# New instruction orders in the token mixer of a two-layer streaming encoder, and the low half of the output projection's input moved from GpSimd to VectorE

## The edit

All four lists of the mixer get a new order. The eight steps `sl:0` to `sl:7` go from GpSimd's list to VectorE's; their operation and their waits stay the same. On ScalarE the step `kn` (a logarithm and an exponential) is added to the steps that load the Ln/Exp table when another is in; in the new order `silu:0` stands ahead of it, which needs the Silu table. In the diff, lists are cut to the stretches that the prediction speaks of.

```diff
 PE_WORK
...
-part:9:0 part:9:1 btok:2 part:9:2 oB:0 part:9:3 Y:2:2 Y:0:2 Z:0:2 Y:1:2 sB:2 Z:2:2 sB:3
-part:10:0 sA:2 sA:3 Y:2:4 part:10:1 Z:1:2 Y:0:4 kt:0 part:10:2 Y:1:4 Z:0:4 part:10:3 Z:2:4
+part:9:0 part:9:1 part:9:2 btok:2 oB:0 Y:2:2 Y:0:2 Z:0:2 sB:2 part:9:3 Y:1:2 sB:3 Z:2:2
+part:10:0 sA:2 sA:3 Z:1:2 part:10:1 part:10:2 Y:2:4 part:10:3 Y:0:4 kt:0 Y:1:4 Z:0:4 Z:2:4
...
-proj:1:5 proj:1:6 proj:0:7 proj:1:7 Su:2
+proj:1:5 proj:1:6 proj:0:7 Su:2 proj:1:7
 ACT_WORK
...
-silu:2 silu:3 eD:1 hi:8:0 hi:8:1 tap:0 pTv:0 btv:0 eD:2 pTv:1 hi:9:0 btv:1 hi:9:1 kn lm:1 lm:2 lm:0
-hi:10:0 hi:10:1 btv:2 tap:1 tap:4 oBv:0 silu:0 silu:1
+eD:1 ex:1 silu:2 hi:7:1 silu:3 hi:8:0 pTv:0 tap:0 eD:2 btv:0 silu:0 hi:8:1 pTv:1 hi:9:0 hi:9:1 kn lm:1 lm:2 lm:0
+hi:10:0 btv:1 btv:2 tap:1 oBv:0 hi:10:1 silu:1
...
-sh:2 osq:2 ktv:1 sh:3 rno:2 sh:4 sh:5 sh:6 hx ktv:2 sh:7
+osq:2 sh:2 ktv:1 sh:3 rno:2 sh:4 sh:5 hx sh:6 ktv:2 sh:7
 DVE_WORK
...
-lo:9:0 lo:9:1 out:7 U:1 out:8 U:0 U:2 W:1 W:2 W:0 lo:10:0 y:2:2 y:0:2
+lo:9:0 out:7 lo:9:1 out:8 U:1 W:1 U:0 U:2 W:2 W:0 lo:10:0 y:2:2 y:0:2
...
-oq:2 cg:1 gg:1 zg:1 og:2 zg:2 lx Suv:1 res:0 Suv:2
+gg:0 cg:1 Rv:2 oq:2 gg:1 og:1 zg:1 sl:2 sl:3 og:2 zg:2 sl:4 sl:5 sl:6 sl:7 lx Suv:1 res:0 Suv:2
 POOL_WORK
...
-sl:0 sl:1 store:r2 sl:2 sl:3 sl:4 sl:5 sl:6 sl:7 store:g1 store:btok store:lc store:r1 store:g2
+store:r2 store:g1 store:btok store:lc store:r1 store:g2
...
-                    elif kind == "sl":                       # GpSimd
-                        me.do(pool.tensor_tensor(o_lo[:, LO_SLOT[k], :], tmp[:, k, 0:T], o_hi[:, k, :].bitcast(F32),
-                                                 ALU.subtract), "o_lo_done")
...
-                    elif kind in ("rstd", "gx", "ed", "eD", "lm", "rno", "ex", "crn") and table != LN_EXP:
+                    elif kind in ("rstd", "gx", "ed", "eD", "lm", "kn", "rno", "ex", "crn") and table != LN_EXP:
                         act.preload_act_table_set(LN_EXP)
...
+                    elif kind == "sl":                       # VectorE
+                        k = SPLIT_ORDER[t]
+                        dve.wait_ge(*S("o_hi_done", t + 1))
+                        if t < 2:
+                            wait_filled(dve, ("vn", 0))
+                            wait_filled(dve, ("Su", 0))
+                        me.do(V.tensor_tensor(o_lo[:, LO_SLOT[k], :], tmp[:, k, 0:T], o_hi[:, k, :].bitcast(F32),
+                                              ALU.subtract), "o_lo_done")
```

More of the change, by code:

```diff
@@ L94 @@
 PE_WORK = work("""
[L95 to L104, removed]
@@ L105 @@
-proj:1:1 on:2 proj:0:2 Su:1 proj:1:2 proj:0:3 proj:1:3 proj:1:4 proj:0:4 proj:0:5 proj:0:6 proj:1:5 proj:1:6 proj:0:7
-proj:1:7 Su:2
+part:0:0 part:0:1 bkc stat part:0:2 part:0:3 part:1:0 part:1:1 part:1:2 part:1:3 sA:0 tail part:3:0 sB:0 part:3:1 ba
+part:3:2 part:3:3 sA:1 part:4:0 sB:1 part:4:1 part:4:2 part:4:3 part:5:0 dcol part:5:1 part:5:2 D:1 part:5:3 D:0
+part:6:0 part:6:1 btok:0 part:6:2 part:6:3 pT:0 part:7:0 part:7:1 pT:1 D:2 part:7:2 part:7:3 G:2 G:1 part:8:0 btok:1
+G:0 part:8:1 part:8:2 part:8:3 part:9:0 part:9:1 part:9:2 btok:2 oB:0 Y:2:2 Y:0:2 Z:0:2 sB:2 part:9:3 Y:1:2 sB:3 Z:2:2
@@ new lines @@
+part:10:0 sA:2 sA:3 Z:1:2 part:10:1 part:10:2 Y:2:4 part:10:3 Y:0:4 kt:0 Y:1:4 Z:0:4 Z:2:4 part:11:0 part:11:1 Y:0:8
+pT:2 pT:3 part:11:2 Z:1:4 Y:2:8 QK:2 Z:0:8 Y:1:8 part:11:3 oB:1 QK:0 Y:0:16 Z:1:8 QK:1 Z:2:8 Z:0:16 part:12:0 Y:1:16
+part:12:1 part:12:2 Z:1:16 Y:2:16 part:12:3 Y:0:32 part:13:0 part:13:1 Y:1:32 Z:0:32 part:13:2 Z:2:16 Z:1:32 part:13:3
+part:14:0 cqk:0 cqx:0 ctok:0 Y:2:32 part:14:1 Y:0:64 Y:1:64 R:0 oC:0 cqk:1 cqx:1 vt:0 Z:1:64 Z:0:64 part:14:2 vt:2
+ctok:1 vn:0 part:14:3 Su:0 vt:1 o:0 kS:1 oC:1 part:15:0 R:1 ctok:2 vn:1 on:0 part:15:1 lc part:15:2 part:15:3 cqk:2
@@ L107 @@
+cqx:2 kS:2 Z:2:32 o:1 oC:2 proj:0:0 cm:0 on:1 cm:1 vn:2 proj:1:0 cv:0 cv:1 R:2 o:2 kt:1 proj:0:1 proj:1:1 kt:2 on:2
+proj:0:2 Su:1 proj:1:2 proj:0:3 proj:1:3 proj:1:4 proj:0:4 proj:0:5 proj:0:6 proj:1:5 proj:1:6 proj:0:7 Su:2 proj:1:7
 """)
 ACT_WORK = work("""
-hi:1:0 rstd hi:1:1 bkv hi:2:0 hi:3:0 hi:3:1 hi:4:0 hi:4:1 gx tap:2 hi:5:0 hi:5:1 hi:6:0 hi:6:1 tap:3 ex:0 ex:1 hi:7:0
-hi:7:1 silu:2 silu:3 eD:1 hi:8:0 hi:8:1 tap:0 pTv:0 btv:0 eD:2 pTv:1 hi:9:0 btv:1 hi:9:1 kn lm:1 lm:2 lm:0 hi:10:0
-hi:10:1 btv:2 tap:1 tap:4 oBv:0 silu:0 silu:1 hi:11:0 qq:0 qq:1 ex:2 ed hi:11:1 ex:3 ktv:0 hi:12:0 pTv:2 pTv:3 hi:12:1
@@ L112 @@
[L112 to L115, removed]
+hi:1:0 bkv rstd hi:1:1 hi:2:0 hi:3:0 hi:3:1 hi:4:0 hi:4:1 gx tap:2 hi:5:0 hi:5:1 tap:3 hi:6:0 ex:0 hi:6:1 hi:7:0 eD:1
@@ new lines @@
+ex:1 silu:2 hi:7:1 silu:3 hi:8:0 pTv:0 tap:0 eD:2 btv:0 silu:0 hi:8:1 pTv:1 hi:9:0 hi:9:1 kn lm:1 lm:2 lm:0 hi:10:0
+btv:1 btv:2 tap:1 oBv:0 hi:10:1 silu:1 hi:11:0 qq:0 qq:1 tap:4 ex:2 ed ex:3 hi:11:1 ktv:0 hi:12:0 pTv:2 hi:12:1 pTv:3
+tap:5 oBv:1 hi:13:0 swap:0 hi:13:1 swap:1 hi:14:0 silu:4 y:0:32 hi:14:1 y:1:32 as:1 as:0 z:0:32 z:1:32 silu:5 hi:15:0
+y:2:32 y:0:64 y:1:64 oCv:0 as:2 vtv:0 hi:15:1 vnv:0 vtv:2 Suv:0 vtv:1 osq:0 hi:16:0 qq:2 sh:0 oCv:1 sh:1 rno:0 lcv
+hi:16:1 vnv:1 gs hi:17:0 zs hi:17:1 osq:1 oCv:2 z:2:32 rno:1 csq:0 csq:1 vnv:2 crn:0 crn:1 osq:2 sh:2 ktv:1 sh:3 rno:2
@@ L116 @@
+sh:4 sh:5 hx sh:6 ktv:2 sh:7
 """)
 DVE_WORK = work("""
[L118 to L125, removed]
-oq:2 cg:1 gg:1 zg:1 og:2 zg:2 lx Suv:1 res:0 Suv:2
+lo:1:0 out:0 lo:1:1 lo:2:0 lo:3:0 lo:3:1 out:1 out:2 lo:4:0 g1 lo:4:1 g2 out:3 sAv:0 sAv:1 conv:2:0 lo:5:0 lo:5:1
@@ new lines @@
+conv:2:1 sBv:0 out:4 sBv:1 mx:0 conv:3:1 lo:6:0 conv:3:0 ndc lo:6:1 out:5 lmx:0 pr:0 lo:7:0 lo:7:1 lmx:1 out:6 lo:8:0
+conv:0:0 conv:0:1 lmx:2 kd:2 lo:8:1 kd:1 kd:0 lo:9:0 out:7 lo:9:1 out:8 U:1 W:1 U:0 U:2 W:2 W:0 lo:10:0 y:2:2 y:0:2
+conv:1:0 z:0:2 conv:1:1 sBv:2 y:1:2 sBv:3 sAv:2 z:2:2 lo:10:1 sAv:3 mx:1 y:2:4 out:9 z:1:2 y:0:4 lo:11:0 z:0:4 pr:1
+y:1:4 lo:11:1 conv:4:0 z:2:4 y:0:8 z:1:4 out:10 aT:2 lo:12:0 y:2:8 z:0:8 y:1:8 lo:12:1 aT:0 y:0:16 z:1:8 lo:13:0
+out:11 aT:1 y:1:16 z:2:8 rotv:0 z:0:16 y:2:16 conv:4:1 out:12 lo:13:1 z:1:16 rotv:1 lo:14:0 conv:5:0 conv:5:1 z:2:16
@@ L127 @@
+cqw:0 cqv:0 ctv:0 lo:14:1 Rv:0 cqv:1 z:0:64 cqw:1 z:1:64 out:13 lo:15:0 qd:1 ctv:1 qs:1 kSv:1 oq:0 out:14 lo:15:1 qs:2
+Rv:1 ctv:2 lo:16:0 og:0 lo:16:1 out:15 cqv:2 qd:2 lo:17:0 cqw:2 kSv:2 sl:0 sl:1 oq:1 lo:17:1 cmv:0 cmv:1 cg:0 zg:0
+gg:0 cg:1 Rv:2 oq:2 gg:1 og:1 zg:1 sl:2 sl:3 og:2 zg:2 sl:4 sl:5 sl:6 sl:7 lx Suv:1 res:0 Suv:2
 """)
 POOL_WORK = work("""
-pad:2 pad:3 ug:1 ug:0 pad:0 last:3 last:2 pad:1 ug:2 pad:4 last:0 pad:5 last:1 last:4 last:5 sl:0 sl:1 store:r2 sl:2
-sl:3 sl:4 sl:5 sl:6 sl:7 store:g1 store:btok store:lc store:r1 store:g2
+pad:2 ug:1 ug:0 pad:3 pad:0 pad:1 ug:2 last:3 last:2 last:0 last:1 last:4 pad:4 pad:5 last:5 store:r2 store:g1
@@ L131 @@
+store:btok store:lc store:r1 store:g2
 """)
@@ L680, in _ @@
                                                      ALU.mult), "spread" if h == H - 1 else None)
-                    elif kind == "sl":
[L682 to L686, removed]
-                        me.do(pool.tensor_tensor(o_lo[:, LO_SLOT[k], :], tmp[:, k, 0:T], o_hi[:, k, :].bitcast(F32),
-                                                 ALU.subtract), "o_lo_done")
                     elif step == ("store", "btok"):
```

## The computation

```python
x = x + 0.5 * swiglu(rmsnorm(x, norm_ffn1), w_gate, w_up, w_down)     # 1024 -> 2816 -> 1024
u = rmsnorm(x, norm_mix) @ w_in                                       # 1024 -> 3848 columns
oa = gated_delta_net(causal_conv(u[q, k, v]), gates)   # 4 heads of 128, triangular solve per chunk
ob = band_attention(u[qb, kb, vb], rel_bias)           # 4 heads of 64
oc = retention(rope(u[qc, kc]), u[vc], u[gc])          # 4 heads of 64
x = x + concat(oa * silu(z), ob, oc) @ w_out                          # 1024 -> 1024
x = x + 0.5 * swiglu(rmsnorm(x, norm_ffn2), w_gate, w_up, w_down)
```

## Where the time went without the edit

| | before |
|---|---|
| time, median of 3 runs | 1371.34 us (1369.79 to 1372.0) |
| profiled execution: time, span | 1371.87 us, 1370.1 us |
| TensorE (PE) busy | 1351.1 us, 99% of the span |
| VectorE (DVE) busy | 815.0 us, 59% |
| ScalarE (ACT) busy | 653.7 us, 48% |
| GpSimd (POOL) busy | 124.4 us, 9% |
| chain that ended last | PE 93%, DVE 3%, ACT 2% |

### Its profile

One profiled execution on the slowest core, in us unless ns is written; L12 is line 12 of the kernel. 1 busy time (PEld: TensorE's weight loads), 2 busy tenths in 40 slices (PEclk: granted clock), 3 DMA queues, 4 the chain that ended last, 5 costly groups with the idle time before them and its releaser, 6 DMA issues.

```text
span 1370.1 us, 25567 instructions
## 1 busy us (share of the span) xinstructions
PE 1351.1 (99%) x10657; PEld 1314.9 (96%) x10657; DVE 815.0 (59%) x1026; ACT 653.7 (48%) x832; POOL 124.4 (9%) x186
## 2 busy tenths in 40 slices
PE   8999999999999999999999999999999999999997
PEld 7999999998898999999999999999989899999997
DVE  5555545498876655554555554456988765555432
ACT  6333334466687533333443333434766864333433
POOL 0200001030003200000120000013000040000010
PEclk9999999999999999999999999999999999999999
DMA  6744445533324544435565444555423244444452
GB/s 201 238 153 153 124 130 149 169 110 93 94 73 142 154 143 146 151 115 150 168 188 180 147 152 119 152 143 158 120 83 95 93 133 154 152 142 135 124 145 77
DMA packets 228028, 190.13 MB, mean 139 GB/s; under 512 B 6109, under 2 KB 225670, under 8 KB 227942
## 3 DMA queue, kind: packets, MB, share of 16 engines
q1 hardware_dynamic: 225278, 181.13, 43.5%
q0 software_dynamic: 2416, 7.55, 1.9%
q10 hardware_dynamic: 248, 0.27, 0.1%
HBM read 184.92 MB, written 5.59 MB: 139 GB/s over the span
## 4 chain that ended last, share of the span: by engine, by line
PE 93%; DVE 3%; ACT 2%; issue 0%; DMA 0%; POOL 0%; DVEq 0%; SPq 0%; ACTq 0%; POOLq 0%
PE psum L741 23%; PE psum L743 23%; PE psum L742 23%; PE psum L898 5%; PE psum L900 4%; PE psum L899 4%; PE psum L843 2%; PE psum L848 1%; PE psum L923 1%; PE psum L925 1%; PE psum L924 1%; DMA tok<-in_x_sample 0%; ACT lm L1414 0%; DVE Vn L1857 0%; PE psum L1017 0%
## 5 line engine op out<-in xcount | busy, mean ns | idle before, releaser
L1195 ACT ACTIVATE whi<-raw 128x2048 fp32r<-128x2048 f32 (+1 forms) x154 | 260.7, 1693 | 533.3 <-PE psum L743 527.8
L741 PE MATMUL psum<-hh,whi 128*128 128x320 f32 x1408 | 437.2, 311 | 3.5 <-DVE wlo L1596 3.2
L1596 DVE TENSOR_TENSOR wlo<-raw,whi 128x2048 fp32r<-128x2048 f32 (+1 forms) x154 | 310.8, 2018 | 217.8 <-ACT whi L1195 217.7
L742 PE MATMUL psum<-hl,whi 128*128 128x320 f32 x1408 | 436.2, 310 | 0.0
L743 PE MATMUL psum<-hh,wlo 128*128 128x320 f32 x1408 | 436.2, 310 | 0.0
L741 PEld LDWEIGHTS psum<-hh,whi 128*128 128x128 f32 x1408 | 265.4, 188 | 5.4 <-DVE wlo L1596 3.4
L742 PEld LDWEIGHTS psum<-hl,whi 128*128 128x128 f32 x1408 | 265.4, 188 | 0.1
L743 PEld LDWEIGHTS psum<-hh,wlo 128*128 128x128 f32 x1408 | 265.3, 188 | 0.0
L741 PE MATMUL psum<-act_hi,whi 128*128 128x320 f32 x704 | 217.9, 309 | 0.0
L742 PE MATMUL psum<-act_lo,whi 128*128 128x320 f32 x704 | 217.4, 309 | 0.0
L743 PE MATMUL psum<-act_hi,wlo 128*128 128x320 f32 x704 | 217.4, 309 | 0.0
(11 more groups left out here) (350 smaller groups left out, 1416.8 us busy)
## 6 DMA issues: line engine op xcount, KB each, us to landing
raw<-in_w_ffn_up SPq DMA_DIRECT2D x44, 1024.0 KB, 5.3
raw<-in_w_ffn_down SPq DMA_DIRECT2D x64, 704.0 KB, 4.7
raw<-in_w_ffn_gate SPq DMA_DIRECT2D x43, 1024.0 KB, 5.3
raw<-in_w_in SPq DMA_DIRECT2D x30, 1024.0 KB, 5.4
raw<-in_w_out SPq DMA_DIRECT2D x8, 1024.0 KB, 5.1
bias_copies<-bias_row POOLq DMA_DIRECT2D x2, 768.0 KB, 6.8
tok<-in_x_prompt SPq DMA_DIRECT2D x2, 512.0 KB
raw<-in_w_ffn_gate SPq DMA_DIRECT2D x2, 512.0 KB, 7.4
```

Of the source, the lines that this page charges most:

```text
L741: pe.matmul(out, wh, hi[:, k0 + k, :], start=start and k == 0, stop=False)
L742: pe.matmul(out, wh, lo[:, slot[k] if slot else k0 + k, :], start=False, stop=False)
L1195: ins = A(whi[:, slot_of(u), 0:n], raw[:, u % RAW, 0:n], ACT.Copy)
L1596: V.tensor_tensor(wlo[:, s, 0:n], raw[:, u % RAW, 0:n], whi[:, s, 0:n].bitcast(F32), ALU.subtract).then_inc(lo_done, 1)
```

## Expected

TensorE was taken to bound the kernel nearly everywhere outside the triangular inverse. Terms -2.6 us (bank wait) and +1.0 us (projection's end) gave -1.6 us: 1369.7 us, 8 in 10 between 1365.5 and 1374.5 us.

## On the chip

Run time went up by 0.6%.

The changed kernel takes 1379.43 us (median of 5 runs, 1377.23 to 1382.09) against 1371.34 us: ratio 1.006, 95% interval 1.0047 to 1.0073. It is 8.1 us slower; the forecast was 1.6 us faster, with a range up to 1374.5 us.

A forecast was written before the change was run, and what follows sets the result against it.

The forecast's parts named there:

- the wait of `sB:3`: Both layers' inverse: a score step waits for a drain of the bank it reuses; another bank and order win 2.6 us.
- only the gaps and the clock can move: Whole kernel: TensorE's matmuls stay the same, so only 5.5 us of idle time and 3.3 us of clock can be won.
- 1.0 us for the projection's end: Mixer's end: lx and res:0 wait for the last sh and sl; third unit's products wait about 0.5 us a layer.
- the table changes pay for themselves: ScalarE ahead of kn and lm: two more table changes, roughly paid for by moving btv:1 behind lm without its wait.
- the way to the other side: Inverse: table changes delay lm, PE waits at Y:2:2 some 2 us a layer, clock falls: about 1376 us; slower given 0.24.
- The clock: Both mixers: granted clock averages 0.83 and 0.92 in the windows cited, about 1.7 and 1.6 us lost.

## Afterwards

### Why the prediction was wrong

The main cause of the outcome, 8.1 us slower, is the new orders of the steps, and not the work that VectorE takes over. With the orders new and the low halves (the eight `sl` steps) still on GpSimd the kernel took 1379.8 us against 1370.8 us for the kernel before on that chip. Put on one granted clock (by a straight line through the runs, 0.92 us for each 0.001 of mean clock), 6.6 of the change's 8.3 us come with the orders alone and 1.7 us more with VectorE's new work. The two overlap: with all old orders and the low halves on VectorE the kernel lost 3.9 us, so VectorE's part is between 1.7 and 3.9 us, as it is counted last or first.

No single stretch of the mixer carries the loss. At equal clock the traces give, for both layers together, 2.6 us up to the step `part:12:0` (the inverse: 39.94 against 37.66 us at clock 1.00, 41.71 against 40.19 us at 0.92, less 1.2 us won ahead of it), 1.7 us from there to `part:15:3`, and 3.8 us behind it (the output projection): 8.1 us. The prediction had -2.6, 0 and +1.0 us there. Kernels with the new orders in part of the mixer alone, low halves on GpSimd, agree by their levels: 2.9 us with the new orders up to `part:12:0`, 4.0 us up to `part:15:3`, 2.2 us behind it alone.

- **Wrong, and the largest miss: the wait of `sB:3` was counted as won in full.** The prediction took off 2.6 us because a score step no longer waits for its bank. That wait did go. But the inverse lost 2.6 us, 5.2 us from the forecast, and new waits stand in place of the old one: `oB:0` waits 1.03 us a layer for an eviction, `Z:0:2` 1.45 in place of 0.96 us, weight halves are waited for 0.8 us a layer, and the first layer has a stall of 1.0 us: about 5.5 us in all. TensorE's idle time in the stretch, 3.1 us in each layer before, didn't fall by those 2.6 us but rose to 4.2 and 3.4 us. With three steps of TensorE's list put back around the first two of them, those two shrank, others of 1.5 and 1.1 us for VectorE appeared, and the kernel took 1379.7 us, no less. VectorE is busy for 33.6 of the 39.9 us of this stretch. That its pace holds the stretch fits what the run shows, but no run frees VectorE there.
- **Wrong: "only the gaps and the clock can move".** The matmuls are the same, yet from `part:12:0` to `part:15:3` the new order takes 45.69 in place of 44.84 us with PE busy throughout, and with the old order put back from `part:12:0` on it took 44.83 us again. The prediction put this term at nothing. TensorE leaves the input projection for small steps eleven times there, nine times before, and more of these go to matmuls on a part of the array; the last section works out what that costs.
- **Wrong in size and in mechanism: 1.0 us for the projection's end.** I priced a low half rightly (0.49 us on VectorE) and expected the products of the projection's third weight unit to wait. In the changed kernel they don't wait; the first and the third block of the projection wait 1.15 and 1.08 us a layer, because the low halves that they need, `sl:0` and `sl:2`, stand behind other steps of VectorE's list. The stretch lost 1.9 us a layer, 3.8 us in all. I had compared VectorE's idle time ahead of `lx` with the work added, and not asked when each result is wanted. With the old orders and the low halves on VectorE at those places, the loss was the same 1.9 us a layer and the kernel took 1375.4 us. With four of them sooner, the third unit did wait, 1.0 us a layer: there the mechanism of the prediction shows. About 1.2 us a layer is the new order's own, since it stands with GpSimd too.
- **Right: the table changes pay for themselves.** ScalarE's step `kn`, ahead of which the new order loads two tables, starts at 319.09 us, before at 319.38 us; the mixer itself begins 0.27 us sooner, so `kn` comes at the same point of it. With `silu:0` put back behind `lm`, which takes both loads away, the kernel took 1380.4 us, no less; ScalarE then waits 3.97 us for VectorE. So the way to the other side that I had named, a late `lm`, isn't what happened. That its 1376 us pointed the right way is luck.
- **The clock.** The inverse with one and the same order took 37.66 us at clock 1.00 and 40.19 us at 0.92. The profiled runs of before and after lose about the same to it over the two layers (3.1 and 3.3 us), so it isn't what sets them apart. Whether the new orders lower the clock stays open: the median clock of the runs was 0.992 with all new orders and GpSimd and 0.995 in the kernel before, but 0.996 with the new orders up to `part:15:3`.

Open, too, is the stall of about 1 us in the first layer that no semaphore ends, which is part of the 2.6 us. It is in the trace of every kernel that has all lists new up to `part:12:0` and in none with the old ones, but not in the second layer, which has the same order.

### What to carry to other kernels

Where every engine walks a fixed list, a step can cost more than its duration: what counts is the distance between when its input is ready and when its list comes to it. Before moving a step to another engine, find the time at which its reader wants it and what stands ahead of it there. A wait that is taken away can come back as another wait, as it did here; look for an engine that is busy through most of the stretch before counting it as won. Cut two traces at the same steps of the list and compare the lengths of the stretches: it shows at once where an order loses time, also where nothing waits, and the granted clock of each stretch stands beside it.

### What was unexpected of the hardware

Leaving a row of 128-row matmuls for a step of small matmuls on a part of the array, and coming back, has a price of its own. TensorE's timeline of the changed kernel around one such step:
```profile
1041.26 0.31 PE L891 MATMUL psum<-hh,wlo 128*128 128x320 f32 x1
1041.50 0.45 PE L986 MATMUL psum<-Vn,U 32*32 32x32 f32 x32
1041.88 0.41 PE L889 MATMUL psum<-hh,whi 128*128 128x320 f32 x1
1042.14 0.31 PE L890 MATMUL psum<-hl,whi 128*128 128x320 f32 x1
1042.28 0.31 PE L891 MATMUL psum<-hh,wlo 128*128 128x320 f32 x1
```
Within the row one matmul starts 0.15 us behind another (1042.14 to 1042.28). Into the 32-row step it takes 0.24 us, so the entry costs 0.09 us. On the way back, the last of the 32 small matmuls stands 0.12 us ahead of the first large one (0.01 us between those before it), and that one holds the next up for 0.26 us: the return costs about 0.22 us. The Trainium skill ("TensorEngine Tiling (Array Packing)", Key Properties) says that changing the tiling mode drains TensorE; the trace agrees and gives the size, about 0.3 us there and back. A step of f32 matmuls on the whole array (128*128) shows no such price:
```profile
396.34 1.06 PE L834 MATMUL psum<-vb,Vt 128*128 128x128 f32 x8
397.15 0.40 PE L889 MATMUL psum<-hh,whi 128*128 128x320 f32 x1
397.38 0.31 PE L890 MATMUL psum<-hl,whi 128*128 128x320 f32 x1
```
Eight of 0.11 us and one large one of 0.15 us make up the 1.04 us from 396.34 to 397.38. So going from the fp32r products to f32 ones is not what costs; working on a part of the array is.

In the stretch from `part:12:0` to `part:15:3` the new order has eight dear entries (0.24 us) in place of six, and eight dear returns in place of five. An estimate from these prices is 2 x 0.09 + 3 x 0.22 = 0.84 us a layer, near the 0.85 us that no wait explains.

A long step's own time can look like such a price. The new list puts the quarter `part:15:1` straight behind a 512-column f32 matmul (`on:0`, two instructions in the trace), and its first matmul holds the next one up for 0.55 us:
```profile
407.07 1.02 PE L1043 MATMUL psum<-Us,cst 128*128 128x512 f32 x2
407.53 0.71 PE L889 MATMUL psum<-hh,whi 128*128 128x320 f32 x1
408.08 0.31 PE L890 MATMUL psum<-hl,whi 128*128 128x320 f32 x1
```
In the kernel before a small step follows `on:0`:
```profile
405.36 1.02 PE L1052 MATMUL psum<-Us,cst 128*128 128x512 f32 x2
406.21 0.27 PE L848 MATMUL psum<-cst,lastc 128*72 128x128 f32 x1
```
There `on:0` takes 0.85 us (405.36 to 406.21); with one large matmul of 0.15 us that is the 1.01 us from 407.07 to 408.08. The place of `on:0` costs nothing.
